# GLU chunks 2 and 3 copied out of PSUM by ScalarE, all convolution taps inside the key tiles, the convolution's LayerNorm ahead of the attention

**Profiler page.** The page is one execution under the profiler, slowest core; times in us unless marked ns, Lnnn a source line. Parts: engine busy times, 40 slices in busy tenths (PEclk is TensorE's granted clock), DMA queues, the critical chain, the costliest instruction groups (busy, mean ns, idle before and its releaser), DMA issues.

```text
span 298.3 us, 5609 instructions; the slowest of 8 cores (294.7 to 298.3 us)
## 1 busy us (share of the span) xinstructions
PE 281.9 (95%) x2068; PEld 257.3 (86%) x2068; DVE 226.5 (76%) x424; ACT 196.2 (66%) x366; POOL 109.3 (37%) x127
## 2 busy tenths in 40 slices
PE   6798997999999996799999998999999999999996
PEld 6798997788877874577899898999999999999996
DVE  1479799989988558656835969989999998686940
ACT  3676888384777662679854597778788876754600
POOL 0307001052767910003375395555556655200000
PEclk9599999799999998999999999999999999999999
DMA  6999877799991292002599988999999999599410
GB/s 157 302 298 311 271 208 201 217 329 197 154 159 59 80 304 113 0 0 70 218 158 155 270 263 258 263 332 294 292 296 304 305 290 303 139 253 323 193 56 19
DMA packets 22619, 62.73 MB, mean 210 GB/s; under 512 B 4152, under 2 KB 9016, under 8 KB 22464
## 3 DMA queue, kind: packets, MB, share of 16 engines
q1 hardware_dynamic: 22592, 62.38, 74.5%
HBM read 61.13 MB, written 5.44 MB: 223 GB/s over the span
## 4 chain that ended last, share of the span: by engine, by line
PE 70%; DVE 10%; DMA 8%; SPq 5%; ACT 3%; issue 2%; POOL 2%; DVEq 0%
PE ps L479 30%; PE ps L480 11%; DMA raw<-in_w_stream 8%; PE ps L549 7%; PE ps L551 7%; PE ps L550 7%; DVE ring L1044 3%; SPq L338 2%; PE ps L602 2%; PE ps L626 2%; PE ps L659 2%; POOL ring L408 2%; SPq L335 1%; ACT ring L794 1%; DVE cv L1138 1%
## 5 line engine op out<-in xcount | busy, mean ns | idle before, releaser
L1044 DVE TENSOR_TENSOR ring<-raw,ring 128x1024 fp32r<-128x1024 f32 x61 | 76.2, 1259 | 15.5 <-ACT ring L794 15.4
L794 ACT ACTIVATE ring<-raw 128x1024 fp32r<-128x1024 f32 x68 | 70.8, 1051 | 13.9 <-DMA raw<-in_w_stream 13.8
L479 PE MATMUL ps<-h,ring 128*128 128x272 f32 x240 | 58.0, 338 | 1.0 <-DVE gs L1379 1.0
L480 PE MATMUL ps<-h,ring 128*128 128x136 f32 x240 | 54.1, 225 | 0.0
L479 PEld LDWEIGHTS ps<-h,ring 128*128 128x128 f32 x240 | 45.0, 188 | 1.1 <-DVE gs L1379 1.1
L480 PEld LDWEIGHTS ps<-h,ring 128*128 128x128 f32 x240 | 45.8, 191 | 0.0
L408 POOL TENSOR_TENSOR ring<-raw,ring 128x1024 fp32r<-128x1024 f32 x7 | 17.6, 2535 | 50.8 <-ACT ring L794 50.8
L549 PE MATMUL ps<-ring,x 128*128 128x512 f32 (+1 forms) x72 | 29.9, 415 | 1.8 <-DVE ta L1113 1.8
L550 PE MATMUL ps<-ring,x 128*128 128x512 f32 (+1 forms) x72 | 29.0, 403 | 0.0
L551 PE MATMUL ps<-ring,x 128*128 128x512 f32 (+1 forms) x72 | 29.0, 403 | 0.0
L461 POOL TENSOR_TENSOR act<-av,act 128x136 fp32r<-128x136 f32 x22 | 21.9, 997 | 18.3 <-ACT act L1016 18.3
(11 more groups left out here) (201 smaller groups left out, 688.6 us busy)
## 6 DMA issues: line engine op xcount, KB each, us to landing
raw<-in_w_stream SPq DMA_DIRECT2D x94, 512.0 KB, 6.5
out_nk_old<-in_cache_k SPq DMA_DIRECT2D x4, 512.0 KB, 24.9
out_nv_old<-in_cache_v SPq DMA_DIRECT2D x4, 512.0 KB, 27.5
xr<-in_xT SPq DMA_DIRECT2D x4, 418.0 KB, 15.1
ckT<-in_kT_c SPq DMA_DIRECT2D x1, 1536.0 KB, 14.2
cvv<-in_v_c SPq DMA_DIRECT2D x1, 1536.0 KB, 10.8
xr<-in_xT SPq DMA_DIRECT2D x4, 294.0 KB, 7.6
y<-in_xT SPq DMA_DIRECT2D x1, 544.0 KB, 5.6
```

Of the source, the lines that this page charges most:

```text
L479: pe.matmul(bank(b, N2).rearrange("p (a n) -> p a n", a=2), w_part(n, 0, k), x, start=first, stop=False)
L480: return pe.matmul(bank(b, NTOK), w_part(n, 1, k), x[:, 0], start=False, stop=last)
L794: act.activation(cut_piece(n)[:, 0, :], raw[:, n % RAWS, :], ACT.Copy).then_inc(w_hi, 1)
L1044: dve.tensor_tensor(w[:, 1, :], raw[:, n % RAWS, :], w[:, 0, :].bitcast(F32), ALU.subtract).then_inc(w_lod, 1)
```

**Timings so far.**

| what | us |
|---|---|
| time, median of 3 runs | 297.24 (297.0 to 298.19) |
| the profiled execution's own time | 300.1 |
| its span on the slowest core (core 0) | 298.3 (cores: 294.7 to 298.3) |
| TensorE busy | 281.9 (95%) |
| VectorE busy | 226.5 (76%) |
| ScalarE busy | 196.2 (66%) |
| GpSimd busy | 109.3 (37%) |
| TensorE busy in 50 to 60, 60 to 110, 110 to 115, 115 to 120, 120 to 125, 125 to 130 | 8.95, 50.0, 3.70, 3.52, 3.54, 4.65 |
| granted clock there | 0.83, 1.00, 1.00, 0.73, 0.93, 1.00 |

**Reference program.**

```python
h = _rms_norm(x, attn_norm_g)
z = h @ w_in                                   # 1024 -> q | k | v | a | g, each 512 wide
q, k, v, a, g = jnp.split(z, ...)
q, k = per-head RMSNorm of q and k             # 8 heads x 64
attn = dilated window attention(q, k, v)       # windows (128,1), (512,4), (2048,16), combined
u = a * jax.nn.sigmoid(g)                      # GLU
c = causal depthwise conv(u, 31 taps) + conv_b
c = jax.nn.silu(_layer_norm(c, conv_ln_g, conv_ln_b))    # LayerNorm over the 512 channels
x = x + concat(attn, c) @ w_out
h = _rms_norm(x, ffn_norm_g)
x = x + (jax.nn.silu(h @ w_gate) * (h @ w_up)) @ w_down  # DFF 2816
```

**Modification.** ScalarE now copies all four GLU chunks out of PSUM (`take_glu`, chunks 2 and 3 into a new SBUF tile `graw`), and the first value and key tiles wait for these copies instead of for `glu_in`. The splitting of pieces 12 to 15 is ordered anew around the GLU on ScalarE and VectorE. More taps stand inside the key tiles, the rest directly behind them; then the whole LayerNorm follows on VectorE and ScalarE, with `low(20)`, `high(21)` and `low(21)` between its steps and before the first mask and the first exponential. TensorE's two sums stand behind the last turned key tile and in the middle of value tile 3.

```diff
+        graw = place("graw", [P, 4, NAG], F32, at - 2 * PC * 4)
...
             def keys(t):
                 if t < 2:
-                    pe.wait_ge(ag_a, 4)
+                    pe.wait_ge(ag_raw, 8)
...
             def vals(t, ks=range(KT)):
                 if t < 2:
-                    pe.wait_ge(ag_a, 3)
+                    pe.wait_ge(ag_raw, 6)
...
                 if n == 1:
-                    pe.wait_ge(q_m, 2)
+                    pe.wait_ge(ln_v, 1)
+                    pe.wait_ge(ln_xc, 1)
...
             turn_keys(NT - 2)
             turn_keys(NT - 1)
+            pe.wait_ge(ln_cs, 1)
+            pe.wait_ge(q_m, 2)
+            ln_sums(2, ln_mm)
             vals(3, range(4))
+            pe.wait_ge(ln_cs, 2)
+            ln_sums(3, ln_vv)
             sample_scores()
             vals(3, range(4, KT))
             scores(1)
-            pe.wait_ge(ln_cs, 1)
-            pe.wait_ge(v_ev, 4)
-            ln_sums(7, ln_mm)
             turn_sample_probs()
-            vals(4, range(4))
-            pe.wait_ge(ln_cs, 2)
-            ln_sums(7, ln_vv)
-            vals(4, range(4, KT))
+            vals(4)
             scores(2)
             turn_probs(1)
-            pe.wait_ge(ln_v, 1)
             vals(5)
...
-            for c in range(2):
+            def take_glu(c):
                 for i, t in enumerate((ta, tg)):
+                    dst = t[:, c, :] if c < 2 else graw[:, 2 * (c - 2) + i, :]
                     act.wait_ge(w_used, 2 * c + i + 1)
-                    act.activation(t[:, c, :], bank(2 * c + i, NAG), ACT.Copy).then_inc(ag_raw, 1)
+                    act.activation(dst, bank(2 * c + i, NAG), ACT.Copy).then_inc(ag_raw, 1)
+
+            take_glu(0)
+            take_glu(1)
             high(8)
             for k in range(KT // 2, KT):
                 xb_high(k)
-            for n in range(9, 12):
-                high(n)
+            high(9)
+            high(10)
+            take_glu(2)
+            high(11)
+            high(12)
             act.wait_ge(x_ms, 2)
             act.activation(rroot[:], rr[:], ACT.Sqrt).then_inc(x_rt, 1)
+            take_glu(3)
...
             for c in range(CT):
-                high(12 + c)
+                if c == 1:
+                    high(13)
+                    high(14)
+                elif c == 2:
+                    high(15)
                 sigmoid(c)
...
             high(18)
             prods(8)
             high(19)
+            prods(4)
             take_values(1)
+            prods(3)
...
             prods((CT - DVE_CT) * TAPS)
+            high(20)
+            take_values(2)
             take_keys(NT - 2)
-            high(20)
             take_keys(NT - 1)
-            high(21)
-            take_values(2)
-            exps(0)
-            take_values(3)
...
             act.wait_ge(ln_xc, 1)
             act.activation(lsq[:], cv[:], ACT.Square).then_inc(ln_sq, 1)
+            high(21)
             act.wait_ge(ln_v, 1)
             act.activation(lr[:], lr[:], ACT.Sqrt).then_inc(ln_rt, 1)
-            take_values(4)
...
             act.activation(mix[:, 4:KT, 0, :], cv[:], ACT.Copy).then_inc(ln_hi, 1)
+            exps(0)
+            take_values(3)
...
+            low(12)
             dve.wait_ge(x_rt, 1)
             dve.reciprocal(rstd[:], rroot[:]).then_inc(x_rs, 1)
...
             glu_in(0)
-            glu_in(1)
-            low(12)
-            glu_out(0)
-            glu_in(2)
             low(13)
             low(14)
+            glu_in(1)
+            glu_out(0)
             low(15)
+            glu_in(2)
             glu_out(1)
             glu_in(3)
             glu_out(2)
...
                 elif t == 2:
                     sample_queries()
+                    taps(2)
                 elif t < NT - 1:
-                    taps(3)
+                    taps(t + 2)
+            taps(DVE_CT * TAPS)
...
+            dve.tensor_reduce(lr[:], cv[:].rearrange("p c n -> p n c"), AX.X, ALU.add).then_inc(ln_cs, 1)
+            low(20)
...
-            low(20)
-            taps(14)
+            dve.wait_ge(ln_mm, 1)
+            dve.tensor_tensor(cv[:], cv[:], over_c(bank(2, NTOK)), ALU.subtract).then_inc(ln_xc, 1)
             low(21)
-            taps(10)
-            mask_min(0)
-            taps(DVE_CT * TAPS)
...
```

More of the change, by code:

```diff
@@ L787, in high @@
                     act.wait_ge(d_pv, 1)
+                elif n == N_K:
+                    act.wait_ge(ag_g, CT)
+                    act.wait_ge(ag_a, CT)
                 elif n == N_K + 1:
@@ L947, in _ @@
             prods((CT - DVE_CT) * TAPS)
+            high(20)
+            take_values(2)
             take_keys(NT - 2)
-            high(20)
             take_keys(NT - 1)
+            act.wait_ge(ln_xc, 1)
+            act.activation(lsq[:], cv[:], ACT.Square).then_inc(ln_sq, 1)
             high(21)
-            take_values(2)
+            act.wait_ge(ln_v, 1)
+            act.activation(lr[:], lr[:], ACT.Sqrt).then_inc(ln_rt, 1)
+            act.wait_ge(ln_n, 1)
+            for c in range(CT):
+                act.activation(cv[:, c, :], cv[:, c, :], ACT.Silu, scale=lgs[:, c:c + 1],
+                               bias=lbs[:, c:c + 1]).then_inc(ln_si, 1)
+            act.wait_ge(ln_si, CT)
+            act.activation(mix[:, 4:KT, 0, :], cv[:], ACT.Copy).then_inc(ln_hi, 1)
             exps(0)
@@ L960, in _ @@
             exps(2)
[L961 to L964, removed]
             take_values(4)
[L966 to L971, removed]
             take_probs(1)
@@ L1103, in glu_in @@
                 g, a = tg[:, c % 2, :], ta[:, c % 2, :]
+                dve.wait_ge(ag_raw, 2 * c + 2)
                 if c < 2:
-                    dve.wait_ge(ag_raw, 2 * c + 2)
                     g_raw, a_raw = g, a
                 else:
-                    dve.wait_ge(w_used, 2 * c + 2)
                     dve.wait_ge(ag_s, c - 1)
                     dve.wait_ge(ag_u, 3 * (c - 1))
-                    a_raw, g_raw = bank(2 * c, NAG), bank(2 * c + 1, NAG)
+                    a_raw, g_raw = graw[:, 2 * (c - 2), :], graw[:, 2 * (c - 2) + 1, :]
                 dve.tensor_tensor(g, g_raw, rstd[:], ALU.mult).then_inc(ag_g, 1)
@@ L1252, in _ @@
                     sample_queries()
+                    taps(2)
                 elif t < NT - 1:
-                    taps(3)
+                    taps(t + 2)
+            taps(DVE_CT * TAPS)
+            dve.wait_ge(cv_m, DVE_CT)
+            dve.wait_ge(cp_m, CT - DVE_CT)
+            dve.wait_ge(cv_b, 1)
+            dve.tensor_reduce(lr[:], cv[:].rearrange("p c n -> p n c"), AX.X, ALU.add).then_inc(ln_cs, 1)
+            low(20)
             def mask_min(m):
@@ L1314, in _ @@
             dve.wait_ge(ln_vv, 1)
-            dve.tensor_scalar(lr[:], bank(7, NTOK), LN_EPS, None, ALU.add).then_inc(ln_v, 1)
+            dve.tensor_scalar(lr[:], bank(3, NTOK), LN_EPS, None, ALU.add).then_inc(ln_v, 1)
             dve.wait_ge(ln_rt, 1)
@@ L1320, in _ @@
             dve.tensor_tensor(cv[:], cv[:], over_c(lr[:]), ALU.mult).then_inc(ln_n, 1)
+            mask_min(0)
+            dve.wait_ge(ln_hi, 1)
+            dve.tensor_tensor(mix[:, 4:KT, 1, :], cv[:], mix[:, 4:KT, 0, :].bitcast(F32), ALU.subtract).then_inc(ln_lo, 1)
+            dve.wait_ge(d_ex, 1)
+            dve.reciprocal(rden[:, 0:1], den[:, 0:1]).then_inc(d_rc, 1)
+            mask_min(1)
+            mask_min(2)
+            normalise(1)
             mask_min(3)
@@ L1324, in _ @@
             normalise(2)
-            dve.wait_ge(ln_hi, 1)
-            dve.tensor_tensor(mix[:, 4:KT, 1, :], cv[:], mix[:, 4:KT, 0, :].bitcast(F32), ALU.subtract).then_inc(ln_lo, 1)
             mask_min(5)
```

**Outcome.** The edit cost 0.67% of the run time.

The change made the kernel slower: 299.55 us median (299.28 to 299.92) against 297.57 (297.0 to 298.19) for the kernel before in the same rounds, a ratio of 1.0067 with a 95% interval of 1.0041 to 1.0093, or about 2.0 us. Measured again on another chip, the ratio was 1.0031 (1.0009 to 1.0054; 299.62 against 298.48). So the loss is 1 to 2 us. Runs in which the cores of one die had a lower clock and took some per cent longer are left out of all times and ratios here.

The account below looks back on a forecast made before the run. TensorE was taken to set the pace from 36 to 150 us, with nearly all of about 9 us winnable given back: -0.3 + 2.8 - 2.3, about 0. Likeliest 297.0 us, range 293.6 to 299.8.

Parts of the forecast that it names:

- about 0.3 us earlier than before: TensorE at the end of the first key tile: leaves it about 0.3 us earlier, despite waits in both first tiles.
- The kinds of loss: VectorE's low parts come later around the GLU, so TensorE waits 1.4 us in each of the first value and key tiles.
- the query sums: VectorE behind the GLU splitting: these sums start near 59 instead of 56.61, and `low(19)` moves by the same 2.3 us.
- The wait inside the first value tile: New TensorE wait of some 1.4 us, from VectorE's later splitting around the GLU.
- Inside the first key tile: New TensorE wait of some 1.4 us, as `low(19)` moves from 65.40 to about 67.7.
- the base of the gain: TensorE's three waits from 36 to 150 us, with lower clock behind the first two: about 9 us could be won.
- The first wait and its lower clock: Ahead of the first value tile: 1.8 us wait goes since ScalarE's copies free the banks; lower clock some 1.5 us.
- the forecast's sum: Whole kernel: -0.3 + 2.8 - 2.3, about 0.
- The LayerNorm's terms: Behind the key tiles: waits of 2.2 and 2.5 us, probabilities turned near 121.8 instead of 119.04, against 2.3 us won back.
- the attention's 2.8 us wait: TensorE's wait ahead of the first scores in the kernel before, 2.8 us, which the change aims to remove.
- the break inside value tile 4: Wait of 1.8 us and sum of 0.5 ahead of the second LayerNorm sum's end; value tile 4 then runs unbroken.
- The way to the other side: Waits inside first key tile and LayerNorm each followed by lower clock, 1.5 us each: 300 us; chance of slower 0.27.

**Why the prediction was wrong.**

**The outcome and its main cause.** The forecast was 297.0 us, no change; the kernel got 2.0 us slower (299.55 against 297.57 us), 1.1 us on a second chip. The main cause is VectorE's row of work (its instructions in program order), which the change made the pace-setter of the middle of the kernel, while it put waits into that row: VectorE waits 1.09 us for the high part of piece 13 and 0.58 us for that of piece 15, which ScalarE now makes behind its sigmoids. Moving just the high parts of pieces 13 to 15 ahead on ScalarE took the changed kernel from 299.62 to 298.2 us, which puts it level with the kernel before (ratio 0.9982, 0.9964 to 1.0001). With the GLU part of the change alone (ScalarE's copies of chunks 2 and 3 and the new order of splitting pieces 12 to 15) the kernel was 0.46% slower (0.20 to 0.71); with the taps and the LayerNorm alone 0.21% (-0.12 to 0.54). The LayerNorm's steps in that row are a second cost, told below; no run took both costs out at once.

**The step that failed: that TensorE leaves the first key tile "about 0.3 us earlier than before".** Counted from VectorE's last addition of squares, TensorE starts the second key tile 0.85 us later (33.95 us against 33.10, means of eight cores), and the first key transpose is as much later (44.90 against 44.05). The kinds of loss were foreseen, and none of these was put too low. VectorE's row, with one more low part ahead of the reciprocal and two waits for ScalarE, reaches the query sums 1.4 us later (22.12 us against 20.70), where 2.3 was forecast. The wait inside the first value tile was put at 1.4 us and is 0.28 us on core 5. Inside the first key tile, also put at 1.4 us, the matmul behind the wait starts 1.48 us after the one ahead of it, where 0.23 is usual: 1.25 us are lost (1.08 us of them listed as idle).

What was wrong was the base of the gain. The prediction took the wait of 1.8 us ahead of the first value tile, and 1.5 us of lower clock behind it, from the one core that the profile page shows, core 0, and counted both as a gain to be won. In the kernel before, the other cores waited 0.5 to 1.7 us there, and only core 0 had the lower clock. Core 2's wait in the kernel before:

```profile
PE ps L549 <- DVE ta L1113: 0.5, 1, 0.5
```

and its cores 0 and 1 from 52 to 56 us (the granted clock is the number ahead of the last two):

```profile
core 0: us, PE busy (x) PEld busy (x) DVE busy (x) ACT busy (x) POOL busy (x), PEclk, DMA share, GB/s
52.00:56.00 4.00, 4.00 (x12) 3.12 (x12) 3.87 (x9) 0.45 (x1) 0.00 (x0) 0.57 0.64 203
...
core 1: us, PE busy (x) PEld busy (x) DVE busy (x) ACT busy (x) POOL busy (x), PEclk, DMA share, GB/s
52.00:56.00 4.00, 4.00 (x19) 3.23 (x18) 3.87 (x13) 0.45 (x1) 0.00 (x0) 1.00 0.90 247
```

12 matmuls at clock 0.57 on core 0, 19 at full clock on core 1. From the common point the first key transpose of before came at 45.4 us on core 0 and at 44.05 in the mean. Against core 0 the change's 44.90 is 0.5 us earlier, close to the forecast; against the mean it is later. The first wait and its lower clock, put at 3.3 us together, less the 1.4 us inside the first value tile, should have brought the step behind the two value tiles 1.9 us forward. It begins 0.4 us earlier (26.00 us against 26.36), and 0.4 us won and 1.25 us lost make the 0.85 us.

The same base runs through the whole sum. On core 0 of the kernel before, the first prompt probabilities were turned at 94.0 us from the common point, so by the forecast's sum (2.8 less 2.3 and 0.3, so 0.2 us of loss) the change should turn them at 94.2; it does so at 94.33 in the mean. But the mean of before is 92.84. Differences that held for the slowest core of a 300.1 us execution were laid on a median of 297.24 us. Such a core is not quite an accident: in the kernel with the taps and the LayerNorm alone, which keeps the GLU as before, again one core of eight had the clock of 0.57 from 52 to 56 us (core 5), and again it was the slowest. What this event adds to the kernel's median time is open.

**The LayerNorm's terms: right in kind, too small on both sides.** The forecast let the attention's 2.8 us wait and the break inside value tile 4 go and put a row of steps in their place: 2.2 us of waiting for the first sum, 2.5 for the second, the turning of the sample's probabilities 2.8 us later, and 2.3 us won back behind it (a wait of 1.8 us and a sum of 0.5). Measured: 2.93 us, 0.98 us (0.8 to 2.3 over the cores), that turning 4.0 us later than the key tiles already were, and 3.4 us won back behind it. The net is a loss of 0.6 us where the forecast had 0.5; as both halves were about 1.1 us too small, that agreement is luck. That the row itself is what holds TensorE there is shown: with pieces 20 and 21 taken out of it and the swish behind the exponentials the kernel was 0.31% faster than before (0.03 to 0.59), GLU part included, the waits for the second sum and for the exponential were gone, and the last output sum came 2.7 us earlier than in the whole change (257.36 us against 260.09).

**The way to the other side.** The forecast named a lower clock behind the new waits at 1.5 us each, and 300 us. Behind the wait inside the first key tile the granted clock stayed at 1.00 on all eight cores (66.6 to 69.6 us). Behind the wait for the first sum it did fall on six cores, but into time that TensorE would have waited anyway: these six waited 0.8 to 1.0 us for the second sum, the two still at full clock 2.3 us, and all eight turned the sample's probabilities within 0.4 us of each other. So the loss has another cause than the one named, and that 300 us lies near the measured 299.55 is luck.

**Do the two parts add up?** In time they do within their intervals (0.46% and 0.21% against 0.67%, and 0.31% on the second chip). In the traces there is more than the sum: at the first prompt probabilities the GLU part alone is 0.9 us late, the taps and the LayerNorm alone 0.2 us, both together 1.5 us. With all taps inside the key tiles VectorE has few gaps left to take up a wait in (7.52 of 13 us busy before on core 5 from 90 to 103 us, 12.76 after). VectorE's first LayerNorm sum shows it: in the whole change it starts 1.24 us later than with the taps and the LayerNorm alone (71.86 us against 70.62 from the common point, means), though TensorE's last key transpose is only 0.85 us later. At the last output sum the GLU part costs 0.8 us where those gaps are left and 1.3 us where they are filled. What stays open: how much of the difference between 2.0 and 1.1 us is the chip and how much the kernel before, whose cores spread more.

**What to carry to other kernels.**

Filling an idle engine with work moved from elsewhere can make it the pace-setter: from then on a wait in its row costs nearly its full length, where before the gaps behind it took up a part. Here two waits of 1.67 us together cost 1.4 us, which moving three high parts ahead on ScalarE won back. So look first at what that engine will wait for. And take the base of a gain from all cores: the core that the profile page shows is the slowest of one execution, and its waits and lower clocks are partly its own (first key transpose at 45.4 us against a mean of 44.05).

**What the runs showed of the hardware.**

The clock fell some time after a wait, and not at the same time on every core. Start, length and form of TensorE's rows in the changed kernel on core 5, behind the 2.93 us wait that ended at 107.23:

```profile
108.26 0.40 PE L550 MATMUL ps<-ring,x 128*128 128x512 f32 x1
108.50 0.40 PE L551 MATMUL ps<-ring,x 128*128 128x512 f32 x1
...
109.55 0.63 PE L551 MATMUL ps<-ring,x 128*128 128x512 f32 x1
109.97 0.63 PE L552 MATMUL ps<-ring,x 128*128 128x512 f32 x1
```

For 1.5 us after the wait the matmuls still started 0.23 us apart, and only then 0.42 us apart; the granted clock was 1.00 (2.4 GHz) from 107.2 to 108.7 us and 0.50 (1.2 GHz) from 109.2 to 112.0. On cores 3 and 6 the sum right behind the wait already ran slowly (0.82 us for its two matmuls, 0.50 on core 5), on core 4 the clock fell only behind the next wait (0.50 from 114 to 116), and on core 2 it stayed at 1.00 up to 118 us. The Trainium skill (TensorE: Matmul & The Clock Gate, Part 1) names two states of the clock, 1.2 and 2.4 GHz; the trace agrees, with 0.50 and 1.00.

ScalarE's change of function from the swish to the exponential put 1.28 us (an ACT_TABLE_LOAD) ahead of the exponential that TensorE waits for. ScalarE's timeline after:

```profile
117.59 0.66 ACT L979 ACTIVATE mix<-cv 128x544 fp32r<-128x544 f32 x1
118.27 1.28 ACT L949 ACT_TABLE_LOAD   x1
119.56 0.94 ACT L949 ACTIVATE probs_s<-probs_s,cols 128x776 f32<-128x776 f32 x1
```

The Trainium skill (ScalarE: Activation LUTs, What ACT_TABLE_LOAD costs) gives 1.283 us for the load and 1.38 us more for a drain, 2.66 us in all. The load agrees; the drain does not show here, as the load starts 0.02 us after the copy ends (117.59 + 0.66 = 118.25) and the exponential 0.01 us after the load. The measured 1.28 us decides.
